# Expert ranks behind a later dot product, and the last rows of w_ada fetched and added earlier, in a PEER encoder layer

### Which function is being tuned?

```python
mod = cond @ w_ada[l] + b_ada[l]
sh1, sc1, g1, sh2, sc2, g2 = jnp.split(mod, 6, axis=-1)
...
expert = i1 * N_KEYS + i2                                  # (T, 8, 16)
gate = jax.nn.softmax(best_s, axis=-1)
act = jax.nn.gelu(jnp.einsum('pd,phkd->phk', xb, pu[eb]), approximate=False)
y = jnp.einsum('phk,phkd->pd', gbk * act, pv[eb])
x = _post_norm(ALPHA * x + g2[:, None, :] * y, ln2_w[l], ln2_b[l])
```

### What was edited?

The late rows of w_ada, fetched before between the last gather of peer_u and the first of peer_v, go in between the gathers of peer_u, one ahead of every second pick from 40 to 54. Their additions, one behind each of the eight groups of weights before, go one behind every fourth look-up product and one behind every second group of the `slots` product. The ranks are made behind dot 31 in place of 24, and the steps behind them move by seven, those of the list's index by eight.

```diff
-GATHERS = [("u", j) for j in range(PICKS)] + [("g2", k) for k in range(G2_FIRST, KD)] + [("v", c) for c in range(CHUNKS)]
+G2_AMONG = 40
+GATHERS = []
+for pick in range(PICKS):
+    if pick >= G2_AMONG and pick % 2 == 0 and G2_FIRST + (pick - G2_AMONG) // 2 < KD:
+        GATHERS.append(("g2", G2_FIRST + (pick - G2_AMONG) // 2))
+    GATHERS.append(("u", pick))
+GATHERS += [("v", c) for c in range(CHUNKS)]
 GATHER = {name: n for n, name in enumerate(GATHERS)}
 G_SLOTS = 12
-AT_RANK, AT_LOOK, AT_PLACE, AT_HOT, AT_INDEX = 24, 26, 34, 36, 44
+AT_RANK, AT_LOOK, AT_PLACE, AT_HOT, AT_INDEX = 31, 33, 41, 43, 52
...
                     mm = pe.matmul(out[:, i * NK:(i + 1) * NK], hot_t[t // BATCH][:, t % BATCH, :], rank[:, :], start=True, stop=True)
                 finish(mm)
+                if n % 4 == 3:
+                    add_late_ada(G2_FIRST + n // 4)
             out = claim("slots")[:, 0:2 * CHUNKS]
...
                 if g < OWN // GROUP - 1:
                     mm.then_inc(hot_e_used, 1)
-            finish(mm)
+                else:
+                    finish(mm)
+                if g % 2:
+                    add_late_ada(G2_FIRST + 4 + g // 2)
...
                                    start=True, stop=True)
                 finish(mm)
-                add_late_ada(G2_FIRST + g)
```

### What does the profiler show before the change?

How to read it: one execution, slowest core, us unless ns; L and a number is a source line. 1 busy time by engine, 2 the same in 40 slices (tenths; PEclk the granted TensorE clock), 3 DMA queues, 4 the chain that set the end, 5 groups by cost and what they waited for, 6 DMA issues and landing times.

```text
span 966.9 us, 10155 instructions; the slowest of 8 cores (954.7 to 966.9 us)
## 1 busy us (share of the span) xinstructions
PE 674.0 (70%) x3440; PEld 330.6 (34%) x3440; DVE 311.2 (32%) x623; ACT 209.8 (22%) x419; POOL 180.2 (19%) x167
## 2 busy tenths in 40 slices
PE   0666678799898788997639924547253059999984
PEld 0321024466345441232223304446152046433221
DVE  4101001203041110002131789928899952000003
ACT  0620043101011010020021119887091001000000
POOL 4000000000000000000000318822144431455420
PEclk9985559779999888998957865677577555799997
DMA  8999999999999999999999999999687996699993
GB/s 248 349 334 346 342 347 332 342 345 335 339 341 335 333 348 339 331 344 343 340 336 346 340 333 325 343 345 339 225 248 251 320 345 216 207 335 341 322 340 106
DMA packets 46443, 306.41 MB, mean 317 GB/s; under 512 B 8513, under 2 KB 8513, under 8 KB 9307
## 3 DMA queue, kind: packets, MB, share of 16 engines
q1 hardware_dynamic: 25005, 181.17, 55.1%
q0 software_dynamic: 19712, 121.85, 37.7%
q10 hardware_dynamic: 1676, 2.75, 0.9%
HBM read 325.99 MB, written 0.52 MB: 338 GB/s over the span
## 4 chain that ended last, share of the span: by engine, by line
PE 35%; DMA 35%; DVE 11%; issue 9%; ACT 7%; SPq 1%; DVEq 1%; ACTq 0%; POOL 0%; POOLq 0%
DMA slot<-w_ada 22%; PE ps L1496 7%; PE ps L1222 7%; DMA slot<-w_in 6%; DMA gathered<-peer_v,index 5%; ACT hot L637 4%; DVE gathered L959 3%; PE ps L1145 3%; PE ps L1201 3%; PE ps L1484 3%; PE ps L1316 3%; DMA slot<-w_out 3%; PE ps L1204 2%; ACT hot L639 2%; PE ps L1158 2%
## 5 line engine op out<-in xcount | busy, mean ns | idle before, releaser
L493 POOL DMA_INDIRECT gathered<-peer_u,expert x64 | 97.9, 1529 | 644.5 <-issue 537.5
L1145 PE MATMUL ps<-slot,cond_pad 128*32 128x512 f32 x704 | 117.0, 777 | 70.9 <-DMA slot<-w_ada 70.9
L959 DVE SCALAR_TENSOR_TENSOR gathered<-gathered,u_twice 128x2048 f32<-128x2048 f32 x64 | 143.3, 2286 | 6.3 <-DVE junk L985 2.9
L1496 PE MATMUL ps<-gathered,w_slot 128*64 128x512 f32 x512 | 116.7, 602 | 5.3 <-DMA gathered<-peer_v,index 4.7
L501 POOL DMA_INDIRECT gathered<-peer_v,index x64 | 66.9, 1045 | 89.2 <-PE ps L1496 42.1
L1145 PEld LDWEIGHTS ps<-slot,cond_pad 128*32 128x32 f32 x704 | 20.9, 123 | 142.2 <-issue 141.4
L1496 PEld LDWEIGHTS ps<-gathered,w_slot 128*64 128x64 f32 x512 | 39.3, 138 | 83.4 <-issue 83.0
L637 ACT ACTIVATE hot<-iota,minus_id 128x128 f32<-128x128 f32 x176 | 53.2, 388 | 3.5 <-ACT hot L639 2.2
L700 DVE TENSOR_TENSOR mods<-ps,mods 128x512 f32<-128x512 f32 x6 | 4.2, 692 | 132.2 <-PE ps L1145 120.8
L1472 PE MATMUL ps<-hot_e,hot 128*128 128x128 f32 x128 | 21.2, 336 | 30.4 <-ACTq L640 23.4
L1101 DVE TENSOR_TENSOR z<-ps,g_row 128x512 f32<-128x512 f32 x2 | 1.4, 682 | 122.0 <-PE ps L1496 122.0
(11 more groups left out here) (291 smaller groups left out, 797.2 us busy)
## 6 DMA issues: line engine op xcount, KB each, us to landing
slot<-w_ada SPq DMA_DIRECT2D x88, 1024.0 KB, 22.2
slot<-w_in SPq DMA_DIRECT2D x44, 1024.0 KB, 22.9
slot<-w_out SPq DMA_DIRECT2D x16, 1024.0 KB, 27.4
slot<-w_q SPq DMA_DIRECT2D x16, 1024.0 KB, 32.7
gathered<-w_ada POOLq DMA_DIRECT2D x8, 1024.0 KB, 18.3
xn<-x_nat SPq DMA_DIRECT2D x4, 1024.0 KB, 13.5
slot<-w_kt SPq DMA_DIRECT2D x4, 1024.0 KB, 19.7
sk_t<-subkeys ACTq DMA_DIRECT2D x1, 1024.0 KB, 13.0
```

Source lines behind the costliest of these rows:

```text
L493: pool.indirect_dma_start(gathered[s][:, :], None, pu_d[:, :], bass.IndirectOffsetOnAxis(ap=expert[:, j:j + 1], axis=0)).then_inc(gathered ...
L959: dve.scalar_tensor_tensor(gathered[s][:, :], gathered[s][:, :], 1.0, u2_twice[:, :], ALU.mult, ALU.mult, accum_out=dots[:, j:j + 1]).then ...
L1145: mm = pe.matmul(ps[32 * c:32 * c + 32, ADA_BANK, :], cond_pad[:, k, :], w[:, c, :], start=k == 0, stop=k == KD - 1)
L1496: mm = pe.matmul(outs[c], w_slot[:, j, :], gathered[s][:, c * CH:(c + 1) * CH], start=j == 0, stop=j == CHUNKS - 1)
```

### How long did it take before?

| | |
|---|---|
| time, median of 3 runs | 972.74 us (970.86 to 974.9) |
| profiled execution | 968.43 us, span of its slowest core 966.9 us |
| spans of the eight cores | 954.7 to 966.9 us |
| PE busy | 674.0 us, 70% |
| VectorE busy | 311.2 us, 32% |
| ScalarE busy | 209.8 us, 22% |
| GpSimd busy | 180.2 us, 19% |
| DMA | 306.41 MB, mean 317 GB/s |
| chain that ended last | PE 35%, DMA 35%, DVE 11%, issue 9%, ACT 7% |

### Faster or slower?

The kernel now needs 1.3% less time.

The changed kernel took 960.81 us (median of 20 runs, 957.05 to 972.73) against 973.87 us for the kernel before beside it: a ratio of 0.9874, 95% interval 0.9861 to 0.9887, or 12.3 us less. The ratio is taken over the runs in which the cores of neither die were held back at a lower clock, so it need not be that of the two medians. The profiled execution took 960.49 us.

A forecast was written before the change was run, and what follows sets the result against it. VectorE and the DMA engines were taken to bind around the change, peer_v gathers behind it; 15 us of additions gone, less 1 for the weights copy, plus 2 for a gather, made 16 us: 957 us, range 948 to 967.

The forecast's parts named there:

- The stretch of weights: Between last dot and sum over experts: eight additions of 1.86 us leave the chain, 15 us go, about 1 comes back.
- The last dot stays where it was: At the end of the dots: VectorE loses 17 to 18 us where it lost 16.8; end at 780 us, give or take 3.
- The later ranks: Behind dot 24: seven dots moved ahead fill VectorE's 16.77 us wait for the count, at the pace of the gathers.
- VectorE's count: Forecast of the last dot's end from VectorE's waits, 6 us for gathers and about 11 for the first late row: 780 us.
- Two more us from a gather already landed: At the start of the sum over experts: buffers free by 780 us let one more peer_v gather land, worth 2 us.

### Why was the prediction right on the time, and where its sum was off?

The kernel became 12.3 us faster (ratio 0.9874, interval 0.9861 to 0.9887) where 16 us were forecast, 957 us against 960.81 measured. That the time lay inside the stated range of 948 to 967 us is in part luck: on another chip the same changed kernel took 971.94 us, 3.2 us less than the kernel before beside it. The main cause of the gain is the one named: TensorE no longer adds the last eight rows of w_ada between the eight groups of weights. From the last dot to the first sum over experts the kernel took 50.5 us before and 36.0 after, on every core. Two other terms were off: the last dot came later where it was to stay, and the two us forecast from a gather already landed did not come. The traced lengths give 14.5 us from the stretch less 5.3 for the dots, about 9; the other 3 us of the measured 12.3 are not accounted for.

*The stretch of weights.* Forecast: 15 us go, 1 comes back for the copy of the last weights. Measured 14.5 us, with that copy bare on the chain for 1.03 us. It is shown to be TensorE's time and not buffers or transfers: with products of the same shapes from resident data put back behind each group, and nothing else, the stretch was 50.5 us again and the kernel slower than before by a ratio of 1.0093, where the changed kernel on a chip of like speed had 0.9967. An addition is four products of 32 columns, which the profile records as eight: each takes 1062 ns by its record, but the eight take 1.86 us, as four at a time start within 0.02 us of each other. The Trainium skill, "TensorE: Matmul & The Clock Gate", Part 3 on packing small matmuls, says that products of 32 columns into different column groups run at the same time; by those starts the trace agrees. Whoever multiplies the mean of a record by the 64 records would have forecast 68 us for the eight additions in place of 15.

*The last dot stays where it was.* This step was off in size, by 5 us on the median core; the latest of the eight last dots started at 783.3 us in place of 778.5. Forecast was an end at 780 us, give or take 3; on the slowest core it ended at 785.4. The working had 17 to 18 us of waits on VectorE: 6 for gathers and 11 for the first late row, in place of 16.8 for the count. Measured were 7.9 us for gathers (2.4 to 13.3 over the cores) and 13.7 us for the row (12.6 to 15.5), and from the first to the last dot 207.4 us in place of 202.1. The order of events was as drawn: on the slowest core the row was in at 681.5 us where 679 were worked out, the fifth look-up product came behind it, and VectorE stood 12.3 us. What misled was the one core that was read. The page shows the slowest, and there the stock of gathers lasted exactly to dot 24 (0.2 us of waits for gathers, 16.8 for the count). On six of the eight cores before, it had run out sooner: 4.2 to 6.8 us of waits for gathers and 9.2 to 12.4 for the count. Seven more dots at the pace of the gathers add to a wait that was already there. The sum did hold where dots started as late as on the core that it was read from: of the four cores of the changed kernel whose first dot came at 576.5 to 577.8 us three took 200.5 to 201.7 us for their dots, and one 206.0; the four whose first dot came at 567 to 571 us took 209.0 to 212.4. With only the ranks and the steps behind them moved, the waits for gathers were 12.5 us on the median core, and the time fell by 0.4%, not by the 1% that the rows of the slowest core promise.

*The later ranks.* That moving the ranks fills the gap before the count was right, but it turned one wait into others. With the rows fetched and added earlier and the ranks left behind dot 24, the ratio was 0.9915 and the three waits 23.3 us together; so the gain needs no later ranks, and they may even cost something: the changed kernel itself had 0.9967 on another chip (intervals 0.9885 to 0.9945 and 0.9946 to 0.9989, just apart). The two parts are not a sum: later ranks alone gave 0.9958 and earlier rows alone 0.9915 on one chip, and both together 0.9967 on another that was within 0.2% of it for the kernel before.

*Waits of VectorE weigh less than they last.* Shifting the first additions by one place cut the wait for the look-up product behind the first row by 9.8 us on the median core (13.9 to 4.1) and the time by 4.1 us, since the waits for gathers rose by 5.8. DMA was all but full: from dot 24 to the last dot its share was 0.96 to 0.99 on the eight cores of the changed kernel, against 0.86 to 0.91 before. The rows now stand in the queue ahead of the last gathers that the dots need. 47 transfers of an estimated 3.07 us from 629.5 us on put the last landing at an estimated 774 us and the end of its dot at 776, where VectorE's count gave 780. The two ends lie so close that a wait of either engine is partly hidden in the other's.

*Two more us from a gather already landed.* The forecast was that one gather of peer_v more would be in when the sum starts, worth 2 us. This term did not come. First to last sum took 121.1 us before and 121.6 after. All twelve buffers were indeed full, by 804 us, and DMA then stood still (shares of 0.15 and 0.00 from 800 to 820 us). But what counts for the sum is the thirteenth gather, which needs a buffer that the sum's own first step gives back, and that was so before as well. On core 1 of the kernel before, where the sum started at 823.1 us, GpSimd issued the twelfth gather once the last addition was done and the thirteenth once the first step of the sum was:

```profile
823.84 1.00 POOL L501 DMA_INDIRECT gathered<-peer_v,index  x1 [4.47 <-PE ps L1158]
827.44 1.00 POOL L501 DMA_INDIRECT gathered<-peer_v,index  x1 [2.61 <-PE ps L1496]
```

The thirteenth was issued 4.3 us behind the start of the sum before and 4.4 us behind it after (823.45 against 819.06 us); over the cores 3.8 to 4.3 and 4.1 to 4.5. From there on both kernels have the same gathers left. That the twelfth landed earlier saved nothing, as the one behind it waited for the same event as before.

*What stays open.* The same changed kernel gained 12.3 us on one chip and 3.2 us on another. The traces show where: against the first chip its first dot came 2.9 us later, the dots took 4.7 us more, nearly all of it waits for gathers (12.1 in place of 7.9), and the sum 2.3 us more. The gathers ran slower there: 332 to 335 GB/s a core from 580 to 660 us in place of 335 to 341. Windows of the same core in a later stretch of the changed kernel, on the first chip and then on the other (columns PE, PEld, DVE, ACT, POOL, clock, DMA share, GB/s):

```profile
870.00:930.00 60.00, 55.26 (x244) 17.91 (x240) 0.00 (x0) 0.00 (x0) 25.69 (x26) 1.00 1.00 334
```

```profile
870.00:930.00 60.00, 54.69 (x244) 17.90 (x240) 0.00 (x0) 0.00 (x0) 28.65 (x29) 1.00 1.00 329
```

With the ranks later and the rows among the gathers the dots follow the gathers, so 1.5% less from DMA is felt, while before the dots took 202.0 to 202.1 us on seven of eight cores of the first chip whatever the moment of their start. This fits the kernel before losing only 0.2% between the two chips and the changed kernel 1.2%, but no trace of the kernel before was taken on the slower chip, so how its dots fared there is argued and not shown. With 202.1 us taken for them on every chip, the lengths of the dots and of the stretch behind them give the measured gain or loss of the six kernels run on the slower chips to within 2 us, but that of the result only to 3.

### What carries over to other kernels?

Work that an engine does between two stages of a chain costs its full time there: look for products that hang on nothing in that stage, and put them where their engine idles; here it was worth 14.5 us, and the proof is to put the cost alone back. Price a wait on several cores and not on the slowest, since the one shown can be one of few whose stock of transfers lasted to it. In a queue that issues in order, a buffer kept by a late consumer stops every transfer behind it: ask when each buffer is wanted again, before moving its consumer back. And a transfer that lands sooner saves nothing while the next one still waits for the same event.

### What did the runs show of the hardware?

In stretches of 60 to 470 us with a DMA share of 0.99 or 1.00 a core of this program got 326 to 341 GB/s, all eight cores at work. The Trainium skill, "HBM Reference", Specifications (TRN2), gives about 358 GB/s for each core when both cores of a pair stream; the trace stays below it on every core.

Not expected: chips differ enough to change a gain from 12.3 to 3.2 us. The kernel before took 973.87, 976.81 and 975.39 us on three of them, a spread of 0.3%, and the changed kernel 960.81 and 971.94 us on two, a spread of 1.2%. And one held buffer silenced the DMA engines of a core for long: with all eight additions of late rows made behind the second step of the list, in place of four in the look-up, GpSimd issued nothing for 25.3 us, and the DMA share fell from 1.00 (700 to 710 us) to 0.43 and 0.19 in the two windows of 10 us that followed.
